# Moving four of layer 1's modulation chunks from the attention stage to the gap behind layer 0's last expert

**Profiler page.** How to read it: one execution, slowest core, us unless ns; L and a number is a source line. 1 busy time by engine, 2 the same in 40 slices (tenths; PEclk the granted TensorE clock), 3 DMA queues, 4 the chain that set the end, 5 groups by cost and what they waited for, 6 DMA issues and landing times. The chain is left out here.

```text
span 2345.3 us, 24486 instructions
## 1 busy us (share of the span) xinstructions
PE 2021.0 (86%) x8692; PEld 1109.8 (47%) x8692; DVE 1055.1 (45%) x1702; ACT 869.1 (37%) x1423; POOL 229.3 (10%) x232
## 2 busy tenths in 40 slices
PE   3999989989869999999994999967887787777776
PEld 1444455554646667677673444434545322222222
DVE  0532256662379999999994114045424110011101
ACT  2211145551247888888884225112121100000000
POOL 2000010000001232232221000010000000000000
PEclk8999999999779999999997999988997899999999
DMA  9233302531448999999976111000026699999997
GB/s 324 59 108 136 133 1 73 164 127 70 179 184 335 377 368 388 372 371 386 376 274 221 62 36 36 0 0 0 0 108 271 280 399 405 408 407 410 406 412 294
DMA packets 79504, 525.15 MB, mean 224 GB/s; under 512 B 7025, under 2 KB 8080, under 8 KB 54864
## 3 DMA queue, kind: packets, MB, share of 16 engines
q1 hardware_dynamic: 66976, 486.55, 52.9%
q0 software_dynamic: 10960, 36.86, 5.8%
q10 hardware_dynamic: 1504, 0.86, 0.1%
HBM read 503.28 MB, written 20.99 MB: 224 GB/s over the span
## 5 line engine op out<-in xcount | busy, mean ns | idle before, releaser
L1230 DVE TENSOR_TENSOR WSPLIT<-RING,WSPLIT 128x1024 fp32r<-128x1024 f32 x384 | 448.5, 1218 | 36.8 <-ACT WSPLIT L1636 35.6
L1636 ACT ACTIVATE WSPLIT<-RING 128x1024 fp32r<-128x1024 f32 x384 | 399.0, 1061 | 97.6 <-PE PS L677 87.9
L677 PE MATMUL PS<-WSPLIT,XSPLIT 128*96 128x512 f32 x1536 | 367.9, 397 | 7.6 <-issue 4.4
L727 PE MATMUL PS<-RING,XR 128*64 128x512 f32 x1024 | 254.6, 650 | 78.3 <-DMA RING<-in_moe_w_up 39.2
L677 PEld LDWEIGHTS PS<-WSPLIT,XSPLIT 128*96 128x96 f32 x1536 | 246.8, 163 | 116.1 <-DVE WSPLIT L1230 9.7
L814 PE MATMUL PS<-RING,UT 128*128 128x512 f32 (+1 forms) x480 | 191.2, 552 | 3.7 <-issue 1.9
L727 PEld LDWEIGHTS PS<-RING,XR 128*64 128x64 f32 x1024 | 74.5, 148 | 247.2 <-issue 132.9
L677 PE MATMUL PS<-WSPLIT,HSPLIT 128*96 128x512 f32 x768 | 185.1, 397 | 4.4 <-DVE WSPLIT L1230 4.3
L1283 DVE TENSOR_TENSOR XR<-XR,PS 128x512 f32<-128x512 f32 x16 | 11.0, 688 | 319.6 <-PE PS L727 319.6
L677 PEld LDWEIGHTS PS<-WSPLIT,HSPLIT 128*96 128x96 f32 x768 | 123.7, 163 | 62.9 <-DVE WSPLIT L1230 7.0
L990 PE MATMUL PS<-RING,UT 128*128 128x512 f32 x320 | 140.2, 596 | 1.3 <-issue 0.8
(11 more groups left out here) (238 smaller groups left out, 2313.6 us busy)
## 6 DMA issues: line engine op xcount, KB each, us to landing
RING<-in_moe_w_gate SPq DMA_DIRECT2D x64, 2048.0 KB, 12.6
RING<-in_moe_w_up SPq DMA_DIRECT2D x64, 2048.0 KB, 13.4
RING<-in_moe_w_down SPq DMA_DIRECT2D x64, 2048.0 KB, 10.5
RING<-in_ada_w SPq DMA_DIRECT2D x24, 2048.0 KB, 10.1
RING<-in_gla_w_in SPq DMA_DIRECT2D x6, 2048.0 KB, 8.4
RING<-in_attn_w_in SPq DMA_DIRECT2D x4, 2048.0 KB, 13.9
xhat<-XR POOLq DMA_DIRECT2D x10, 512.0 KB, 17.2
RING<-in_gla_w_out SPq DMA_DIRECT2D x2, 2048.0 KB, 9.9
```

The source lines that it names most:

```text
L677: last = mm(bank(out + nn)[0:NPAD, :], X[:, x_part, kk, :], w[:, w_part, nn * BW:(nn + 1) * BW], start=(kk == 0 and x_part + w_part == 0), ...
L727: last = mm(o.rearrange("p (x k) -> p x k", k=4), X, w.rearrange("p (x k) -> p x k", k=KD)[:, :, 4 * nn:4 * nn + 4], start=(kk == 0), stop ...
L1230: v.tensor_tensor(w[:, 1], RING[:, sl, k * D:(k + 1) * D], w[:, 0].bitcast(F32), ALU.subtract).then_inc(slot_free[sl] if k == 3 else s.low, 1)
L1636: a(WSPLIT[:, buffer_of(e, i), 0], RING[:, sl, k * D:(k + 1) * D], ACT.Copy).then_inc(s.high, 1)
```

**Starting point.**

| what | value |
|---|---|
| time, median of 3 | 2347.96 us (2344.37 to 2348.74) |
| profiled execution, its own time | 2347.09 us |
| its span | 2345.3 us |
| granted TensorE clock, mean | 0.942 |
| TensorE matmuls (PE) busy | 2021.0 us, 86% |
| VectorE busy | 1055.1 us, 45% |
| ScalarE busy | 869.1 us, 37% |

**Reference program.**

```python
for layer in range(DEPTH):
    m = jnp.split((s_lat @ ada_w[layer] + ada_b[layer])[:, None, :], 6, axis=-1)
    mc = jnp.split((s_ctx @ ada_w[layer] + ada_b[layer])[:, None, :], 6, axis=-1)
    u = rms_norm(h, norm1_g[layer]) * (1 + m[1]) + m[0]
    uc = rms_norm(hc, norm1_g[layer]) * (1 + mc[1]) + mc[0]
    ...                                   # attention (layer 0) or GLA (layer 1) gives y, yc
    h = h + m[2] * y
    u = rms_norm(h, norm2_g[layer]) * (1 + m[4]) + m[3]
    h = h + m[5] * expert_choice_ffn(u, moe_router[layer], moe_w_gate[layer], moe_w_up[layer], moe_w_down[layer])
    if not last:
        ...                               # the same for hc with mc
```

**Change tried.** Chunks 4 to 7 of layer 1 (vectors 2 and 3) leave the attention stage. Vector 2 takes the place that vector 4 had in layer 0's routing stage, and vectors 3 and 4 (chunks 6 to 9) are computed in stage 6 behind the last expert. Their weights go to ring slots 0 to 3, loaded behind the last expert weights. All loads of `gla_w_in` now follow the readback of the residual, where the first was issued ahead of it, and their slots rotate by one. In ScalarE's program the copies of chunks 6, 7 and 8 stand ahead of the squares, and that of chunk 9 between the third and the fourth square.

```diff
-        plan += [(("ada", l, c), ...) for l in range(2) for c in range(12) if (0, 3) < (l, c) < (1, 8)]
+        plan += [(("ada", l, c), ...) for l in range(2) for c in range(12) if (0, 3) < (l, c) < (1, 4)]
         plan += [(("wout", 0, h), s) for h, s in enumerate((2, 5))]
-        plan += [(("ada", 1, 8 + h), s) for h, s in enumerate((2, 5))]
+        plan += [(("ada", 1, 4 + h), s) for h, s in enumerate((2, 5))]
         plan += [(("moe", 0, e, s), s) for e in range(E) for s in range(SLOTS)]
-        plan += [(("gla", c), 3 + c % 3) for c in range(6)]
+        plan += [(("ada", 1, 6 + h), h) for h in range(4)]
+        plan += [(("gla", c), 3 + (c + 1) % 3) for c in range(6)]
...
-        for what, l, i in ada_steps(1, range(4)):
+        for what, l, i in ada_steps(1, range(2)):
             for piece in range(4 if what == "chunk" else 1):
                 at = ada_rest.pop(0)
                 ada_pieces.append((at, what, l, i, piece))
...
-        ada_at |= {("route", 0, i): [x] for i, x in enumerate(ada_steps(1, (4,)))}
+        ada_at |= {("route", 0, i): [x] for i, x in enumerate(ada_steps(1, (2,)))}
+        ada_at |= {("readback", i): [x] for i, x in enumerate(ada_steps(1, (3, 4)))}
...
 # SyncE
-            for c in range(1, 7):
+            for c in range(1, 4):
                 load_ada(1, c)
...
-            load_ada(1, 7)
...
-                                  2: lambda: [load_ada(1, c) for c in (8, 9)]}
+                                  2: lambda: [load_ada(1, c) for c in (4, 5)]}
             w = A["gla_w_in"][0].rearrange("(p k) n -> p k n", p=P)
+            for c in range(6, 10):
+                load_ada(1, c)
+            sp.wait_ge(moe[0].readback0, 16)
+            sp.wait_ge(moe[0].readback1, 16)
             for c in range(6):
                 load(("gla", c), w[:, :, c * BW:(c + 1) * BW])
-                if c == 0:
-                    sp.wait_ge(moe[0].readback0, 16)
-                    sp.wait_ge(moe[0].readback1, 16)
...
 # TensorE and VectorE, stage 6
             experts(0)
+            for i in range(6):
+                ada(("readback", i))
...
 # ScalarE, stage 6
             experts(0)
-            squares(1, 0, TT, moe[0])
+            for i in (0, 1, 3):
+                ada(("readback", i))
+            squares(1, 0, range(TT // 2), moe[0])
+            ada(("readback", 4))
+            squares(1, 0, range(TT // 2, TT), moe[0])
```

More of the change, by code:

```diff
@@ L142, in build @@
         plan += [(("win", c), c % 2) for c in range(5)]
-        plan += [(("ada", l, c), 5 if l == 0 or c % 2 == 0 else 1) for l in range(2) for c in range(12) if (0, 3) < (l, c) < (1, 8)]
+        plan += [(("ada", l, c), 5 if l == 0 or c % 2 == 0 else 1) for l in range(2) for c in range(12) if (0, 3) < (l, c) < (1, 4)]
         plan += [(("wout", 0, h), s) for h, s in enumerate((2, 5))]
-        plan += [(("ada", 1, 8 + h), s) for h, s in enumerate((2, 5))]
+        plan += [(("ada", 1, 4 + h), s) for h, s in enumerate((2, 5))]
         plan += [(("moe", 0, e, s), s) for e in range(E) for s in range(SLOTS)]
-        plan += [(("gla", c), 3 + c % 3) for c in range(6)]
+        plan += [(("ada", 1, 6 + h), h) for h in range(4)]
+        plan += [(("gla", c), 3 + (c + 1) % 3) for c in range(6)]
         plan += [(("wout", 1, h), s) for h, s in enumerate((5, 3))]
@@ L538, in _ @@
                                   3: lambda: after_phase(4),
-                                  2: lambda: [load_ada(1, c) for c in (8, 9)]}.get(s, lambda: None)) for s in (0, 1, 3, 4, 2, 5)])
+                                  2: lambda: [load_ada(1, c) for c in (4, 5)]}.get(s, lambda: None)) for s in (0, 1, 3, 4, 2, 5)])
             w = A["gla_w_in"][0].rearrange("(p k) n -> p k n", p=P)
+            for c in range(6, 10):
+                load_ada(1, c)
+            sp.wait_ge(moe[0].readback0, 16)
+            sp.wait_ge(moe[0].readback1, 16)
             for c in range(6):
                 load(("gla", c), w[:, :, c * BW:(c + 1) * BW])
-                if c == 0:
-                    sp.wait_ge(moe[0].readback0, 16)
-                    sp.wait_ge(moe[0].readback1, 16)
             after_phase(11)
@@ L1580, in squares @@
             def squares(l, w, tiles, updated):
-                for t in range(tiles):
+                for t in tiles:
                     if w == 0:
@@ L1819, in _ @@
             a(by_slice(MROW[:, 0, :]), bank(4, 2).rearrange("p (k x) -> p k x", k=KD), ACT.Copy).then_inc(outp[0].gate_act, 1)
-            squares(0, 1, TT, outp[0])
+            squares(0, 1, range(TT), outp[0])
             end(act, "act")
@@ L1952, in _ @@
             a(by_slice(MROW[:, 0, :]), bank(4, 2).rearrange("p (k x) -> p k x", k=KD), ACT.Copy).then_inc(outp[1].gate_act, 1)
-            squares(1, 1, LT, outp[1])
+            squares(1, 1, range(LT), outp[1])
             end(act, "act")
```

**Predicted.** The prediction took TensorE to set attention's pace, with VectorE close behind; 10 us saved there less 2 us net in the gap, routing an even exchange, gave 8 to 9 us: 2339.5 us, range 2333 to 2347.

**After the run.** Run time stayed within half a per cent, down by 0.39%.

| | before | changed |
|---|---|---|
| time, median of 10 | 2348.35 us (2344.37 to 2352.75) | 2339.93 us (2332.91 to 2347.56) |
| ratio to before | | 0.9961, 95% interval 0.9948 to 0.9973 |
| profiled execution, its own time | 2347.09 us | 2339.02 us |
| its span | 2345.3 us | 2337.2 us |
| granted TensorE clock, mean | 0.942 | 0.942 |

The kernel became 0.39% faster, 8.4 us by the medians and 8.1 us by the two spans. These are the same lines of the page after the change, 40 slices of 58.4 us. Counted from 1, the DMA digit falls from 5 to 2 in slice 8 and from 1 to 0 in slice 10, since four chunk loads are gone from there, and rises from 6 to 9 in slice 22, where the four loads behind the last expert weights run.

What follows compares the result with a forecast made beforehand.

Steps and rivals of the forecast that it cites:

- the forecast was 10 us: Attention stage: time saved on TensorE once sixteen pieces and two turns leave 18 steps, at most 19 us, expected 10 us.
- a third of the steps return nothing: Attention: a third of the 18 steps save no time, as the softmax chain through VectorE is close behind.
- the rest 0.85 us each: Attention: the other 12 of the 18 steps each return about 0.85 us.
- forecast 2 us net: Gap behind the last expert: it costs about 2 us net after crediting a warm TensorE.
- Two terms: Gap: four loads may hold the last scatter or readback some 2 us; chunks and turns, 22 us, end just inside.
- A third term: Gap, on ScalarE: chunk 8's copy near the readback's landing and chunk 9's between the squares cost about 1.5 us.
- the gain from a warm TensorE: End of the gap: TensorE stays warm, worth about 1.5 us at the projection's start with the norm's turns.

**Why the prediction was right in time and partly wrong in its reasons.**

**The main cause of the gain.** TensorE paced the part of attention from which the pieces left, and moving them shortened attention by 10.5 us (the output projection starts at 513.89 instead of 524.39 us). A piece is two of a chunk's eight products, 1.05 us of TensorE's time, and each of 18 steps of attention's pair loop had one, or a turn in its place. With idle products put back at these 18 steps and nothing else, the stretch from step 27 to the output projection grew from 77.05 to 84.44 us, of 86.94 before the change. That was TensorE's time, not the price of the loads, copies or additions.

**Attention: the forecast was 10 us, 10.5 were measured, but the reason for the half that did not return was wrong.** I said that a third of the steps return nothing, because VectorE's chain is close behind, and the rest 0.85 us each. The runs show three free steps in 18, not six, and a fourth, the first of the 18, that returned 0.43 us. In the stretch from step 27 on lie 17 of the 18 steps, 14 of them outside the waits. Idle products at all of them (84.44 us) against idle products only where TensorE waits (70.79 us) give 13.65 us, or 0.975 us for each of the 14. What took part of that back was TensorE's clock. Without a piece the wait for VectorE is 2.02 us long instead of 1.04, and behind it the granted clock was 0.60 in 3.35 us, that is mostly at the 1.2 GHz level and partly at 2.4. With idle products in the four waits the clock stayed at 1.00 and the stretch went from 77.05 to 70.79 us, 1.57 us for each fall. The kernel before had one such fall, at the end of the stage, where no piece was left, and the changed one has four. In the kernel before that one fall can be seen by itself: the two steps with it are 1.57 us longer than in the kernel with idle products at all 18 steps, where the clock stayed up. The rest by which the kernel before is longer than that one, 0.93 us, is, to within 0.05 us, two pauses of TensorE of 0.31 us behind the last piece of a chunk and 0.36 us of waiting for VectorE behind a turn's two additions; no copy and no load shows in it. So 13.65 and 0.93 us were saved and three new falls of 1.57 us lost, which is the 9.89 us by which the stretch became shorter.

That 10 was forecast and 10.5 measured was luck: three steps too many were called free and the others put at 0.85 us instead of 0.975, which made the sum too small, and the falls of the clock, 4.7 us, were left out, which made it too large. The row with the 2.02 us wait was in my hands, and I read from it only that the piece there had been free. The slow groups right behind the same wait in the kernel before, 1.26 us for eight transposes that take 1.09 elsewhere, showed that emptying it could have a price. The Trainium skill, "TensorE: Matmul & The Clock Gate", section "Why this matters for your kernels", advises against idle gaps between bursts of matmuls, as the engine then goes back to its half clock. It names longer gaps than these; here the clock fell behind waits of 2.02 us, and the measurement decides.

**The gap: forecast 2 us net, measured 3.0 us.** Two terms were right. I gave the loads 2 us on the last scatter or the readback, and the scatter took 8.05 us to the readback's issue instead of 5.77. With the chunks computed from what lay in the ring and no loads it took 5.79 us, so the 2.28 us are the loads'; in all six profiles with the four loads it was 8.05 us or more. The DMA share during the scatter was 1.05 with the loads, 0.47 without. The Trainium skill, "DMA: Bandwidth & Descriptors", section "Queues, rings and completion order", says that each DMA engine takes turns packet by packet among the queues that have work for it; a scatter that slows down beside loads of another queue agrees with that. The chunks fitted into TensorE's idle time, forecast 22 us and measured 22.9 us (1251.77 to 1274.62), though chunk 8 ran at a lower clock (0.72) and took 5.33 us instead of 3.63. A third term was too large: the copies on ScalarE cost 0.5 us instead of the forecast 1.5, since chunk 8's copy was done before the readback landed and only chunk 9's stood in the way. The last 0.26 us lie between the readback's issue and the first square.

**The step that failed in the gap is the gain from a warm TensorE.** I credited 1.5 us because TensorE would be busy in the gap. It was, but only to 1274.6 us; then it waited 5.85 us for the squares and the barrier, the clock was 0.60 in the first 7.6 us of the norm's transposes (0.62 before), and the projection's first output took 8.89 us (8.76 before; 8.86 in a second profile of the changed kernel). None of the credit came. That wait alone does not explain it. Two other kernels with the same chunks in the gap, one with idle products in attention's waits and one without the four loads, waited 5.86 us too, and there the projection started at clock 1.00 and its first output took 7.23 and 7.22 us; in two more it took 9.0 and 9.2 us. So the size was well judged, 1.7 us, but whether it comes is not settled by work earlier in the gap, and what settles it was not found. Idle products right up to the norm's transposes kept the clock at 1.00 through them (11.92 us to the projection instead of 12.92). But those products were too long and held the barrier up, so that the kernel took 2346.03 us. Whether a filler of the right length gains anything there was not tried.

**What stays open.** Readback to first square varies between 6.7 and 8.3 us from profile to profile, so the last microsecond of the gap is not settled. The idle products in attention's waits made the kernel 9.3 us faster than the changed kernel in the same rounds (2332.31 and 2341.64 us), of which 6.3 us are theirs; most of the rest lies, in the two profiles, ahead of attention's changed steps, where the kernels are alike, and behind the gap. Nor is each 2.02 us wait followed by a slow clock: in the kernel with idle products at four steps without a wait, three of its four 2.02 us waits were, and with idle products at all 18 steps the one wait of 2.02 us that remained was not. What decides that was not found.

**What to carry to other kernels.**

Work taken off a busy TensorE returns what it cost only where no other engine ends the wait behind it; and where the clock falls behind the emptied wait, a part of the return is lost again, 4.7 us of 14.6 here. So look for slower groups right behind each such wait, and leave a piece in exactly those steps: here four pieces' worth of products in them cost nothing and gave 6.3 us. Work moved into an idle stretch brings its loads along, and these meet the transfer that ends the stretch: 2.3 us here. Do not count on it to warm what follows: behind the same 5.9 us of idle time the next projection's first output took 7.2 us in two profiles and 8.9 to 9.2 us in four.

**What the runs showed of the hardware that I had not expected.**

- In attention, where TensorE was busy 17.6 of 20 us with the wait counted in, the clock fell behind a wait of 2.02 us in four of four places in two profiles of the changed kernel, in three of four with idle products at other steps, and not at the one that was left with idle products at all 18 steps; behind a wait of 1.04 us it fell nowhere in attention. Adding 4 us of useless products took 6.3 us off.
- A long wait is not needed: in three profiles of seven chunk 8 in the gap took 5.33 us instead of 3.63 (granted clock 0.72 there in the changed kernel), and no wait since the last expert product was longer than 0.78 us.
- Products with 32 output rows cost 0.45 us each when they alternate between two groups of 32 PSUM rows (eight in 3.63 us) and 0.885 us when they all go to the same rows (six in 5.31 us, at clock 1.00). The Trainium skill, "TensorE: Matmul & The Clock Gate", section "Why this matters for your kernels", tells of running small products side by side by giving each its own 32 output partitions; the two durations agree with that.
